# A hybrid decoder layer on eight cores: VectorE's small operations of the attention stage made fewer, and some of them moved to GpSimd

## The diff under test

- **Maximum.** `reduce_max` now writes the negated maximum itself, and L1354 and L1359 are gone. The factor 1/8 goes into the queries instead: ACT scales `q_rows` by 1/8 of what it took (`att_query_scale`, one DVE operation more in stage 1), and the exponential has no scale.
- **Row weights by branch.** The clamp L1367 is gone. For each of the three branches there is a reciprocal, and an operation that holds it below 1e30 and multiplies with the gate: per head three reciprocals and three multiplications of 128 x 1, where there were two clamps, two reciprocals and two multiplications, half of them of 128 x 2. The multiplication is a `tensor_scalar` (one tensor, a number and a per-row scalar) and no longer a `tensor_tensor`. Each branch waits for its own exponential.
- **Pair sums.** The operation L1302 and ACT's copy L1287 are gone. Four operations of 64 x 128 read PSUM and the weighted part and write `att_y_near` and `att_y_far`, already in the right partitions. One addition of 128 x 128 makes `att_y_T`.
- **To POOL.** The query copies of heads 4 to 15, and, but for the last pair, that addition and the low part. The high part (ACT) moves from step 3 to step 5 of eight, the low part from step 3 to step 6.

```diff
+        aqscale = tile(ctx, "att_query_scale", [1])
...
-        mx, nm, ls, lm, li = (tile(sc3, n, [2, 3]) for n in ("row_max", "neg_max", "row_sum", "row_sum_held", "row_sum_inv"))
+        nm, ls, li = (tile(sc3, n, [2, 3]) for n in ("neg_max", "row_sum", "row_sum_inv"))
...
-        ylo, yT = tile(sc3, "att_y_lo_part", [2 * P]), tile(sc3, "att_y_T", [P])
+        ya, yb, yT = (tile(sc3, n, [P]) for n in ("att_y_near", "att_y_far", "att_y_T"))
...
+                nc.vector.tensor_scalar(aqscale[:], rstd[:, col], ATT_SCALE, None, ALU.mult).then_inc(aq_scale, 1)
...
-            nc.scalar.activation(qrow[:, 0:HALF], ps[:, 0, :], ACT.Copy, scale=rs_own).then_inc(qa_out, 1)
+            act.wait_ge(aq_scale, 1)
+            nc.scalar.activation(qrow[:, 0:HALF], ps[:, 0, :], ACT.Copy, scale=aqscale[:]).then_inc(qa_out, 1)
...
-        def query_dve(dve, p):
+        def query(engine, ops, p):
 
             if p >= 4:
-                dve.wait_ge(att_s, 2 * (p - 4) + 2)
-            nc.vector.tensor_copy(q1[0:64, p % 4, :], q2[0:64, p, :].bitcast(F32)).then_inc(q_set, 1)
+                engine.wait_ge(att_s, 2 * (p - 4) + 2)
+            ops.tensor_copy(q1[0:64, p % 4, :], q2[0:64, p, :].bitcast(F32)).then_inc(q_set, 1)
...
-                nc.scalar.activation(out, src, ACT.Exp, bias=nm[:, p % 2, b:b + 1], scale=ATT_SCALE,
+                nc.scalar.activation(out, src, ACT.Exp, bias=nm[:, p % 2, b:b + 1],
...
-                act.wait_ge(att_w, 2 * p - 3 + part)
+                act.wait_ge(att_w, 3 * (p - 2) + (1 if part == 0 else 3))
...
-        def pair_act(act, pair):
-
-            act.wait_ge(y_sum, 2 * pair + 2)
-            if pair >= 1:
-                act.wait_ge(y_T, pair)
-            nc.scalar.activation(ylo[0:64, :], ysum[64:128, :], ACT.Copy).then_inc(y_lo, 1)
-
...
-            if pair >= 1:
-                dve.wait_ge(y_T, pair)
             nc.vector.tensor_tensor(ysum[:], ps[:, O_BANK, 2 * P:4 * P], wsel[:].rearrange("p a n -> p (a n)"), ALU.mult)\
                 .then_inc(y_sum, 1)
             dve.wait_ge(y_sum, 2 * pair + 1)
-            nc.vector.tensor_tensor(ysum[:], ps[:, O_BANK, 0:2 * P], ysum[:], ALU.add).then_inc(y_sum, 1)
-
-        def pair_dve(dve, pair):
-
-            dve.wait_ge(y_lo, pair + 1)
             if pair >= 1:
-                dve.wait_ge(y_hi, pair)
+                dve.wait_ge(y_T, pair)
             for a in range(2):
-                at = slice(a * P, (a + 1) * P)
-                done = nc.vector.tensor_tensor(yT[64 * a:64 * a + 64, :], ysum[0:64, at], ylo[0:64, at], ALU.add)
-            done.then_inc(y_T, 1)
-
-        def pair_lo_dve(dve, pair):
-            dve.wait_ge(y_hi, pair + 1)
+                here, at = slice(64 * a, 64 * a + 64), slice(a * P, (a + 1) * P)
+                for part, out in ((a, ya), (1 - a, yb)):
+                    half = slice(64 * part, 64 * part + 64)
+                    done = nc.vector.tensor_tensor(out[here, :], ps[half, O_BANK, at], ysum[half, at], ALU.add)
+            done.then_inc(y_sum, 1)
+
+        def pair_add(engine, ops, pair):
+
+            engine.wait_ge(y_sum, 2 * pair + 2)
+            if pair >= 1:
+                engine.wait_ge(y_hi, pair)
+                engine.wait_ge(att_y, pair)
+            ops.tensor_tensor(yT[:], ya[:], yb[:], ALU.add).then_inc(y_T, 1)
+
+        def pair_lo(engine, ops, pair):
+            engine.wait_ge(y_hi, pair + 1)
             hi, lo = turned[1]
-            nc.vector.tensor_tensor(lo[:, pair, :], yT[:], hi[:, pair, :].bitcast(F32), ALU.subtract).then_inc(att_y, 1)
+            ops.tensor_tensor(lo[:, pair, :], yT[:], hi[:, pair, :].bitcast(F32), ALU.subtract).then_inc(att_y, 1)
...
-                if s % 8 == 2 and s >= 8:
-                    pair_act(act, s // 8 - 1)
-                if s % 8 == 3 and s >= 8:
+                if s % 8 == 5 and s >= 8:
                     pair_hi_act(act, s // 8 - 1)
...
             if part == 0:
-                nc.vector.reduce_max(mx[:, i, 1:2], two_banks(0), AX.X).then_inc(att_mx, 1)
-                dve.wait_ge(att_mx, 3 * p + 1)
-                nc.vector.tensor_scalar(nm[:, i, 1:2], mx[:, i, 1:2], -ATT_SCALE, None, ALU.mult).then_inc(att_nm, 1)
+                nc.vector.reduce_max(nm[:, i, 1:2], two_banks(0), AX.X, negate=True).then_inc(att_nm, 1)
             else:
-                nc.vector.reduce_max(mx[:, i, 2:3], two_banks(2)[:, 0:NWIN * P], AX.X).then_inc(att_mx, 1)
-                nc.vector.reduce_max(mx[:, i, 0:1], ps[:, 3, P:P + DH], AX.X).then_inc(att_mx, 1)
-                dve.wait_ge(att_mx, 3 * p + 3)
-                nc.vector.tensor_scalar(nm[:, i, 0:3:2], mx[:, i, 0:3:2], -ATT_SCALE, None, ALU.mult).then_inc(att_nm, 1)
+                nc.vector.reduce_max(nm[:, i, 2:3], two_banks(2)[:, 0:NWIN * P], AX.X, negate=True)
+                nc.vector.reduce_max(nm[:, i, 0:1], ps[:, 3, P:P + DH], AX.X, negate=True).then_inc(att_nm, 1)
...
-            i, b = p % 2, slice(1, 2) if part == 0 else slice(0, 3, 2)
-            n = 2 * (2 * p + part)
-            g = gates[:, 3 * p + 1:3 * p + 2] if part == 0 else gates[:, 3 * p:3 * p + 3:2]
-            dve.wait_ge(att_exp, 3 * p + (1 if part == 0 else 3))
-            nc.vector.tensor_scalar(lm[:, i, b], ls[:, i, b], 1e-30, None, ALU.max).then_inc(att_c, 1)
-            dve.wait_ge(att_c, n + 1)
-            nc.vector.reciprocal(li[:, i, b], lm[:, i, b]).then_inc(att_c, 1)
-            dve.wait_ge(att_c, n + 2)
+            i = p % 2
+            branches = (1,) if part == 0 else (2, 0)
+            for n, b in enumerate(branches):
+                dve.wait_ge(att_exp, 3 * p + 1 + part + n)
+                nc.vector.reciprocal(li[:, i, b:b + 1], ls[:, i, b:b + 1]).then_inc(att_c, 1)
             if p >= 4:
                 dve.wait_ge(att_t, turned_by(p - 4, 1))
-            nc.vector.tensor_tensor(rg[:, p % 4, b], li[:, i, b], g, ALU.mult).then_inc(att_w, 1)
+            for n, b in enumerate(branches):
+                dve.wait_ge(att_c, 3 * p + 1 + part + n)
+                nc.vector.tensor_scalar(rg[:, p % 4, b:b + 1], li[:, i, b:b + 1], 1e30, gates[:, 3 * p + b:3 * p + b + 1],
+                                        ALU.min, ALU.mult).then_inc(att_w, 1)
...
             for s in range(STEPS):
+                if s % 4 == 1 and s // 4 + 4 < HEADS:
+                    query(pool, nc.gpsimd, s // 4 + 4)
+                if s % 8 == 3 and s >= 8:
+                    pair_add(pool, nc.gpsimd, s // 8 - 1)
                 if s % 4 == 3 and s + 6 < STEPS:
                     weigh_pool(pool, next_part(s - 1)[0])
+                if s % 8 == 6 and s >= 8:
+                    pair_lo(pool, nc.gpsimd, s // 8 - 1)
```

More of the change, by code:

```diff
@@ L346, in layer @@
         x_sq, x_ms, x_rms, x_rstd, x_ks = sem("x_sq"), sem("x_ms"), sem("x_rms"), sem("x_rstd"), sem("x_key_scale")
+        aq_scale = sem("att_query_scale")
         kv_out, kr_out, kw_out = sem("kv_out"), sem("kr_out"), sem("kw_out")
@@ L868, in stage2_act @@
             act.wait_ge(multiplied, n_mult(B_QA + 1))
-            nc.scalar.activation(qrow[:, 0:HALF], ps[:, 0, :], ACT.Copy, scale=rs_own).then_inc(qa_out, 1)
+            act.wait_ge(aq_scale, 1)
+            nc.scalar.activation(qrow[:, 0:HALF], ps[:, 0, :], ACT.Copy, scale=aqscale[:]).then_inc(qa_out, 1)
             split_act(act, B_QR)
             act.wait_ge(multiplied, n_mult(B_QA + 3))
-            nc.scalar.activation(qrow[:, HALF:D], ps[:, 1, :], ACT.Copy, scale=rs_own).then_inc(qa_out, 1)
+            nc.scalar.activation(qrow[:, HALF:D], ps[:, 1, :], ACT.Copy, scale=aqscale[:]).then_inc(qa_out, 1)
             split_act(act, B_QR + 1)
@@ L1002, in stage2_dve @@
             for p in range(4):
-                query_dve(dve, p)
+                query(dve, nc.vector, p)
             dve.wait_ge(g_exp, 1)
@@ L1091, in layer @@
         tq_done, q_hi, q_lo, q_set = sem("q_turned"), sem("q_hi"), sem("q_lo"), sem("q_rows_set")
-        att_s, att_mx, att_nm, att_exp = sem("att_scores"), sem("att_max"), sem("att_neg_max"), sem("att_exp")
+        att_s, att_nm, att_exp = sem("att_scores"), sem("att_neg_max"), sem("att_exp")
         att_c, att_w, att_p = sem("att_weight_steps"), sem("att_weights"), sem("att_probs_weighted")
@@ L1095, in layer @@
         w_sel, y_sum = sem("sel_weight_T"), sem("att_y_parts")
-        y_lo, y_T, y_hi, att_y = sem("att_y_lo_part"), sem("att_y_T"), sem("att_y_T_hi"), sem("att_y_T_lo")
+        y_T, y_hi, att_y = sem("att_y_T"), sem("att_y_T_hi"), sem("att_y_T_lo")
         v_hi, v_lo = sem("v_hi"), sem("v_lo")
@@ L1375, in weigh_pool @@
         def weigh_pool(pool, p):
-            pool.wait_ge(att_w, 2 * p + 2)
+            pool.wait_ge(att_w, 3 * p + 3)
             for kind, at in (("win", slice(0, NWIN * P)), ("cmp", slice(NWIN * P, NWIN * P + DH))):
@@ L1407, in stage3_dve @@
                         hi_dve(dve, b)
-                if s % 4 == 1 and s // 4 + 4 < HEADS:
-                    query_dve(dve, s // 4 + 4)
```

(9 more changed lines are left out.)

## The computation

```python
h = rmsnorm(x, g_pre_mix);  z = h @ w_in                 # queries, keys, values, gates of both mixers
# mixer A: 16 heads of 64, 2 key/value heads; for each head and block of 128 queries
s = (q @ k.T) * 64 ** -0.5                               # three branches: compressed, selected, window
p = exp(s - max(s)) * mask;  p = p / maximum(sum(p), 1e-30)
o = g_cmp * (p_cmp @ v_cmp) + g_sel * (p_sel @ v_sel) + g_win * (p_win @ v_win)
# mixer B: retention, 4 heads, keys of 128, values of 256, then a norm and silu(g_r)
mix = (m_a * (y_a @ w_branch_a) + m_b * (y_r @ w_branch_b)) @ w_out
x = x + rmsnorm(mix, g_post_mix)
h = rmsnorm(x, g_pre_ffn)
f = (silu(h @ w_ffn_gate) * (h @ w_ffn_up)) @ w_ffn_down # width 2816
x = x + rmsnorm(f, g_post_ffn)
```

## The kernel as it stood

| | us |
|---|---|
| median of 3 runs (568.17 to 572.22) | 569.36 |
| profiled execution: span of its slowest core, core 3 | 566.5 |
| spans of its eight cores | 560.5 to 566.5 |
| between the span and the median (start, end, run to run) | 2.9 |
| stages: attention, 257 to 420 us of core 3 | 163 |

### Its profile

One profiled execution on the slowest core, in us unless ns is written; L12 is line 12 of the kernel. 1 busy time (PEld: TensorE's weight loads), 2 busy tenths in 40 slices (PEclk: granted clock), 3 DMA queues, 4 the chain that ended last, 5 costly groups with the idle time before them and its releaser, 6 DMA issues.

```text
span 566.5 us, 6900 instructions; the slowest of 8 cores (560.5 to 566.5 us)
## 1 busy us (share of the span) xinstructions
PE 494.5 (87%) x2517; PEld 410.4 (72%) x2517; DVE 408.5 (72%) x562; ACT 303.1 (53%) x484; POOL 289.9 (51%) x208
## 2 busy tenths in 40 slices
PE   1699999999999859988798878989787769899995
PEld 1478888888888759967686667777675558688874
DVE  1648736643477964487979999998757998867685
ACT  2545325233155725645676556566367368766773
POOL 1165534563464493182849457364864832563540
PEclk9989999999999979979989999999798889899999
DMA  7944122011237993132322223234439759999970
GB/s 200 335 145 168 71 75 76 19 56 37 104 134 233 276 325 80 47 142 99 124 76 75 75 82 141 76 149 149 151 147 292 263 207 309 319 325 344 343 270 37
DMA packets 15041, 93.11 MB, mean 164 GB/s; under 512 B 1952, under 2 KB 2080, under 8 KB 5408
## 3 DMA queue, kind: packets, MB, share of 16 engines
q1 hardware_dynamic: 13824, 86.57, 44.4%
q0 software_dynamic: 1184, 6.11, 4.1%
HBM read 90.25 MB, written 0.52 MB: 160 GB/s over the span
## 4 chain that ended last, share of the span: by engine, by line
PE 49%; DVE 27%; ACT 8%; DMA 6%; issue 5%; POOL 3%; SPq 1%; POOLq 1%; DVEq 0%; ACTq 0%
PE ps L323 14%; PE ps L325 14%; PE ps L324 14%; DVE w_lo_ring L319 5%; DMA w_raw_ring<-weights 4%; PE ps L702 3%; DVE att_y_T L1311 2%; DVE row_max L1352 2%; DVE probs_T_lo_even L1250 2%; DVE neg_max L1359 2%; DMA w_raw_last<-weights 2%; DVE probs_T_lo_odd L1250 2%; ACT w_hi_ring L276 2%; DVE row_max L1356 2%; DVE row_weight L1373 2%
## 5 line engine op out<-in xcount | busy, mean ns | idle before, releaser
L319 DVE TENSOR_TENSOR w_lo_ring<-w_raw_ring,w_hi_ring 128x2048 fp32r<-128x2048 f32 (+1 forms) x28 | 84.1, 3023 | 19.9 <-ACT w_hi_ring L276 19.8
L299 POOL TENSOR_TENSOR w_lo_ring<-w_raw_ring,w_hi_ring 128x2048 fp32r<-128x2048 f32 x10 | 51.5, 5154 | 61.9 <-ACT w_hi_ring L276 61.9
L276 ACT ACTIVATE w_hi_ring<-w_raw_ring 128x2048 fp32r<-128x2048 f32 (+1 forms) x38 | 70.6, 1874 | 21.1 <-DMA w_raw_ring<-weights 21.1
L306 POOL TENSOR_TENSOR w_lo_ring<-w_raw_ring,w_hi_ring 128x1024 fp32r<-128x1024 f32 x30 | 72.1, 2424 | 3.7 <-ACT w_hi_ring L282 3.7
L323 PE MATMUL ps<-w_hi_ring,x_T_hi_odd 128*128 128x512 f32 (+2 forms) x172 | 66.6, 387 | 4.7 <-DVE w_lo_ring L319 4.6
L325 PE MATMUL ps<-w_lo_ring,x_T_hi_odd 128*128 128x512 f32 (+2 forms) x172 | 64.6, 376 | 0.0
L324 PE MATMUL ps<-w_hi_ring,x_T_lo_odd 128*128 128x512 f32 (+2 forms) x172 | 64.6, 376 | 0.0
L1381 POOL TENSOR_TENSOR probs_win_cmp<-probs_win_cmp,row_weight 128x640 f32<-128x640 f32 (+1 forms) x32 | 25.1, 805 | 64.2 <-DVE row_weight L1373 64.2
L513 DVE SCALAR_TENSOR_TENSOR ret_state_pre<-ps,const_table,ret_state_pre 128x512 f32<-128x512 f32 x48 | 33.1, 751 | 30.4 <-PE ps L325 30.4
L323 PE MATMUL ps<-w_hi_ring,x_T_hi_even 128*128 128x512 f32 x64 | 27.4, 427 | 17.0 <-DVE w_lo_ring L528 13.3
L323 PEld LDWEIGHTS ps<-w_hi_ring,x_T_hi_odd 128*128 128x128 f32 x172 | 33.1, 192 | 11.7 <-issue 3.5
(11 more groups left out here) (336 smaller groups left out, 1497.2 us busy)
## 6 DMA issues: line engine op xcount, KB each, us to landing
w_raw_ring<-weights SPq DMA_DIRECT2D x52, 1024.0 KB, 6.7
w_raw_last<-weights SPq DMA_DIRECT2D x11, 1024.0 KB, 9.4
w_raw_late<-weights SPq DMA_DIRECT2D x6, 1024.0 KB, 8.3
x_rows<-x SPq DMA_DIRECT2D x8, 512.0 KB, 4.3
x_T_raw<-x_T SPq DMA_DIRECT2D x7, 512.0 KB, 5.2
w_raw_more<-weights SPq DMA_DIRECT2D x2, 1024.0 KB, 10.0
gain_rows<-gains POOLq DMA_DIRECT2D x1, 1536.0 KB, 13.2
rope_tables<-rope SPq DMA_DIRECT2D x1, 1152.0 KB, 21.9
```

The source lines that it names most:

```text
L276: nc.scalar.activation(split_of(b)[0], raw_of(b), ACT.Copy).then_inc(block_hi, 1)
L299: nc.gpsimd.tensor_tensor(lo, raw_of(b), hi.bitcast(F32), ALU.subtract).then_inc(block_lo_pool, 1)
L306: done = nc.gpsimd.tensor_tensor(lo[:, at], raw_of(b)[:, at], hi[:, at].bitcast(F32), ALU.subtract)
L319: nc.vector.tensor_tensor(lo, raw_of(b), hi.bitcast(F32), ALU.subtract).then_inc(block_lo, 1)
```

## Forecast, written ahead of the run

DVE, its operations waiting for POOL, was taken to make PE late in the attention stage. 19 us of PE idle plus 3 us of clock gave 22 us: 566.5 - 22 + 2.9 = 547 us, range for all 538 to 560.

## Measured

The edit saved 5.5% of the run time.

The changed kernel is faster. The first comparison has a median of 547.61 us (6 runs, 540.63 to 578.89) beside 570.79 for the kernel before, ratio 0.945, 95% interval 0.938 to 0.952. Four of those six executions were disturbed by a lower granted clock on some of the cores, which the ratio leaves out; so the 547.6 is not the kernel's own time. Timed again, beside two of the experiments, the same code took 540.76 (6 runs, 539.29 to 541.80) beside 573.27, ratio 0.943 (0.939 to 0.947).

What follows compares the result with a forecast made beforehand.

Steps and rivals of the forecast that it cites:

- about 141 us: Attention stage (stage 3) after the change: 163 - 22 = 141 us, with PE the fullest engine.
- rival 1: Attention stage: ACT waits for weight loads, or the new multiplication for POOL; 10 us of gain lost, 557 us; chance 0.20.
- rival 3: End of the chain: the weight stream, not PE, sets the end, so stage 4 waits; 569 us; chance 0.08.
- main case: Whole kernel: forecast of 547 us, own range 541 to 553 (idle left 1 to 9 us, clock 0 to 6.5); chance 0.58.
- rival 2: Attention stage: all 24.3 us of PE idle and the whole 6.5 of the clock gained; 538 us; chance 0.10.
- Two of its signs: Attention stage, profile after: no PE wait of 2 or 3 us for L1250, and DVE busy near 98 us.
- the clock's term: Attention stage: granted clock 0.96 loses 6.5 us; half of the slow stretches counted as gone, 3 us.
- PE's idle time: Attention stage: of 24.3 us of PE idle, 5 us kept, giving a gain of 19 us.
- DVE's busy time: Attention stage: 58.2 us removed, 13.0 added, net 45 us; DVE falls from 143 to 98 us.
- Those of its seven weight copies stay: Attention stage: nearly all DVE waits for POOL go, but those of its seven weight copies remain.
- The query move: Attention stage: query copies (L937) leave DVE for POOL, taking 9.5 us off DVE; their cover on POOL counted as whole.
- POOL's term: Attention stage: 26 new POOL operations at 0.4 us, 10 us (up to 63), POOL at 107 of 163.

Runs made afterwards that it cites:

- the pieces: GpSimd's half weight blocks cut in four operations of 128x256: on the kernel before, ratio 0.973; on the change with query copies on VectorE, 548.2 us, ratio 0.957.
- the bias by one: Kernel before, with the bias of two numbers a row (L1359) made by two operations of one number: ratio 0.988 to the kernel before.

## Looking back

### Why the prediction was right, and where it was not

Faster, by DVE's waits for POOL, with stage 3 at "about 141 us" (142.0 on core 7, 141.0 to 143.5 on seven cores), the loads hidden (ACT's high parts in the stage waited 0.4 us in all for weights, and the new multiplication never for POOL, against both halves of rival 1) and the time from the stage's end to the span's end unchanged (143.5 us before, 144.6 after, core 7; against rival 3): so far it held. 541 lies in the range and at the edge of the main case, between 547 and rival 2's 538. Two of its signs did not come: one wait of PE for DVE's low part of 3.0 us is left, and DVE is busy 108 us, not 98.

- **The stage's loss was mis-sized, 22 us for 27.** The end point was right and the start was not: 163 was core 3's, while the other cores stood at 170. Nearly all of the miss is the clock's term: 3 us taken from core 3's 0.96, 9.0 measured on core 7. Rival 2's condition, all of the clock and all idle time, did not occur (7.1 us of idle stayed, where I kept 5), but the clock alone gave more than its 6.5. On core 3, from whose rows the forecast is worked out, the stage lost only 17.3 us; its span still lost 27.7, because the core came to the stage 7.9 us earlier, and nothing in the forecast counts on that. That the sum for core 3 ends 6 us from the measured time is in part luck.
- **PE's idle time:** 19 us forecast, 18.1 measured on core 7, 17.4 in the mean of the eight.
- **DVE's busy time:** 45 us off forecast, 36.1 measured (144.3 to 108.1). The groups of the change lose 48 us. Against them stand 4.3 us in the copies of weight blocks and 3.5 in the norm, and the overlap of some 0.08 us of each of the 47 records that went, 3.8 us, which a sum over groups counts twice. "Those of its seven weight copies stay" was too mild: a wait that goes from one operation comes back in part at the next.
- **Small slips in the working:** 15 x 0.32 is 4.8, not 4.9; the main case's own terms (idle left 1 to 9 us, clock 0 to 6.5) give 540 to 554, not 541 to 553. And the clamp of two numbers was called spared by its mean of 159 ns, where it had hardly met a POOL operation: with the pieces it took up to 4.34 us, and beside the bias by one the product of two numbers 2.1. The rule drawn for the `tensor_scalar` of two numbers holds for the clamp as well.
- **The query move is the step that failed.** It was counted with 9.5 us of DVE's time. Alone it costs 1%, on top of the maximum nothing or 0.2%, and undone in the whole it loses nothing. In its place the runs show that the copy was waiting for POOL like the rest, that the wait passed to L1359, and that the copy on POOL closes gaps between POOL's operations. Rival 1 had said it in half a sentence, that more operations on POOL are more chances to wait: L1359 went from 980 to 1,339 ns. The Trainium skill's rule that it named (SBUF — State Buffer, Who interferes with whom), that the shared ports go to one engine for a whole instruction, agrees with these runs. I had weighed the queue behind POOL, where nothing was late, and not DVE in front of it.
- **POOL's term held:** 10.3 us for 25 operations in the stage, against 10 forecast; its busy time rose by 7.8.
- **Maximum, weights, pair sums:** each is a gain alone (2.5, 0.7 and 1.6%) and the spared forms are spared: 0.21 us for the multiplication, 0.29 for the operations of pairs.

### What to carry to other kernels

Where short operations of one engine wait inside their records for another engine, count an edit not by the busy time of its row but by the operations that can wait which remain behind it: change all of them, or the next one takes the wait. Moving a short operation onto the engine that is waited for is worth little and can cost; giving it a form that does not wait (an operand in PSUM, a `tensor_scalar` of one number a row, ScalarE) spares that operation wherever it stands, though a part of its wait can still come back at the next. And read a stage's length on every core: the slowest core was late before the stage began, and its stage was the shortest of the eight.

### What the runs showed of the hardware

- DVE, waiting for POOL, is not sure of its turn at the end of POOL's current operation: in the earlier trace rows it got in between two halves, after the change it waited 3.42 us through three boundaries, with the pieces 10.7 us through some fifteen on one core, with the like on four more. What decides between the two the runs don't show. A gap of 1.7 us or more in POOL's row ended the five long copies and core 7's norm; on core 4 the norm took 2.97 us and ended 0.3 ahead of POOL's row.
- Pieces cost POOL little: 4 x 760 = 3,040 ns for 2,420 in one, 26% more.
- The granted clock rose as the waits went: 0.93 in the stage of core 7 before, where PE stood idle for 25.2 us with twelve waits of up to 3.4, 0.98 with 7.1 us of idle and 1.00 in the two versions whose query copies are on VectorE or ScalarE, also with 7 us; the query copies alone, with a longest wait of 4.1 us, stood at 0.89. The sum of the idle time does not settle it: the maximum alone had 0.99 with 20.6 us of idle, the pair sums alone 0.94 with 21.5, and core 2 of the change had 1.00 with 8.8.
